# A two-layer encoder trunk on eight cores: a new order of work for all engines, and three weight remainders moved from VectorE to GpSimd

## Chip, cores and metric

One Trainium2 chip, all 8 of its cores. Each core runs the same program on its own 128 rows (tokens) of the output and on what comes before them. The metric is the device time of the slowest core in microseconds (us), as the median of the timed runs.

## What is computed

Two layers over a sequence of 1024 tokens with 1024 features, in float32. Layer 0 has two mixers beside each other, A (chunks of 64 tokens, 9-chunk band, learned relative bias) and B (forgetting attention over all earlier tokens); layer 1 is a sliding window of 128 tokens with 16 query heads over 2 key heads, rotary positions and sinks.

```python
def layer_ab(x, norm_g, w_in, rel_bias, f_bias, w_out):
    h = rms_norm(x, norm_g)
    proj = h @ w_in
    qa, ka, va, qb, kb, vb, f_logit, gate = split_cols(
        proj, [W_A, W_A, W_A, W_B, W_B, W_B, N_HEADS_B, W_A + W_B])
...
    y = jnp.concatenate([ya.reshape(b, s, W_A), yb.reshape(b, s, W_B)], axis=-1)
    y = y * jax.nn.silu(gate)
    return x + y @ w_out

def layer_c(x, norm_g, w_in, sinks, w_out):
    h = rms_norm(x, norm_g)
    proj = h @ w_in
    q, k, v, gate = split_cols(proj, [W_QC, W_KVC, W_KVC, W_QC])
...
    y = sliding_window_sink_gqa(q, k, v, sinks).reshape(b, s, W_QC)
    y = y * jax.nn.silu(gate)
    return x + y @ w_out
```

`reference` applies `layer_ab`, then `layer_c`, then a last `rms_norm`.

## The kernel before

**Numbers in two parts.** Each float32 operand of a product is kept as a leading part (`HI`, rounded to fp32r) and a remainder (`LO`, the operand minus its leading part). A product is three matmuls: `TERMS = ((HI, HI), (HI, LO), (LO, HI))`. For a weight block the sync engine (SP) loads the raw numbers (`load.n`, L608), ScalarE copies out the leading part (`hi.n.h`, `act_split`, L613), and VectorE or GpSimd subtracts (`lo.n.h`, `split_lo`, L618). n is the number of the block, h its half; a half is 128 x 1024 numbers. The products of rows have the same two steps: ScalarE the leading part (L978, `act_hi`), VectorE the remainder (L982, `dve_lo`).

**Blocks.** Blocks 0 to 15 are layer 0's input weights: for each of four windows of four heads (kinds B, A, B, A) a V, a Q, a K and a G (gate) block, in three slots of memory. Block 16 starts the tail: 16 to 19 are the output weights of layer 0 (rows 0 and 1, 4 and 5, 6 and 7, 2 and 3 of eight), 20 the keys and values of layer 1, 21 to 28 its queries and gates, 29 to 32 its output weights. The tail has its own table of slots and a table of who makes which remainder:

```python
TAIL_LO = "PV PV VV PV PP PV PP PP PP PV PP PV PP PP PP PP PP".split()

def splits_lo(n, h):

    takes = "PP" if n < TAIL else TAIL_LO[n - TAIL]
    return "pool" if takes[h] == "P" else "vector"
```

A pair of letters is a block, a letter a half: P for GpSimd, V for VectorE. In the traces the raw output weights are `WRRAW` and their parts `WR`, the others `WRAW` and `W`.

**Attention steps.** A window w has six steps s: `scores.w.s` (TensorE, L1041, into one of two banks `S`, in two pieces), `rows.w.s` (VectorE, L1117: adds the bias, takes the row minimum into `nmpart` and `negm`), `exp.w.s` (ScalarE, L1085), `probs.w.s` (transposes on TensorE L973, parts on ScalarE L978 and VectorE L982), `values.w.s` (L1065), `added.w.s` (VectorE, L1136 or L1139), `fold.w.s` (L1079), `gated.w.s` (L1159, into `YTF` or `YTP`). `scores` needs the keys `KX` and queries `QX` of its head pair (L811 to L828). The bias tile of kind A is built by GpSimd (`bias.w.s`, L1212 to L1223) from a table that SP loads into `HK`; that of kind B is a broadcast by SP (`BIAS_B`, `BIAS_P`).

**Output of layer 0.** `y.i.ks` transposes the gated rows (i = 0 the halo tile `yTP`, i = 1 the own tile `yTF`; ks the feature blocks) and `O.n.i.ks` multiplies them by the output weights; n is a half of the columns. A word ending in :a or :b is the first or second half of a group's matmuls.

**Order.** Five strings, `TENSOR_ORDER`, `SCALAR_ORDER`, `VECTOR_ORDER`, `GPSIMD_ORDER` and `SYNC_ORDER`, hold every engine's work word by word. Each engine issues its words in that order and waits on semaphores for what a word needs; a wait holds all that stands behind it. At the start SP loads the transposed x (`x.n`), the first weights (`first.q`) and the plain rows (`rows.n`, into four buffers `XN`). The row n >= 4 waits for ScalarE's square n - 4 (`wait(sp, s_ss, n - 3)`). The first V groups need only `x` and `first`; their evacuation and the keys and queries need the row norms.

Of the kernel before, what the change touches and what calls it, by code (L numbers as in the profile page):

```python
# [158 lines left out]
probs.0.4 Q.1.1:b fold.0.3 Q.1.0:a Q.1.0:b K.1.1:a K.1.1:b K.1.0:a K.1.0:b K.1.3:a probs.0.5 values.0.4 scores.1.0
K.1.3:b K.1.2:a K.1.2:b scores.1.1 G.1.0:a scores.1.2 fold.0.4 G.1.0:b values.0.5 G.1.1:a fold.0.5 probs.1.0 G.1.1:b  # L160
V.2.6:a V.2.6:b V.2.2:a V.2.2:b values.1.0 scores.1.3 V.2.3:a V.2.3:b probs.1.1 fold.1.0 V.2.7:a V.2.7:b probs.1.2
V.2.5:a V.2.5:b values.1.1 scores.1.4 V.2.1:a scores.1.5 fold.1.1 V.2.1:b V.2.0:a V.2.0:b V.2.4:a probs.1.3 values.1.2
V.2.4:b Q.2.0:a fold.1.2 Q.2.0:b Q.2.1:a values.1.3 Q.2.1:b probs.1.4 fold.1.3 K.2.1:a K.2.1:b K.2.0:a K.2.0:b K.2.3:a
K.2.3:b values.1.4 scores.2.0 probs.1.5 fold.1.4 K.2.2:a K.2.2:b G.2.1:a values.1.5 G.2.1:b scores.2.1 probs.2.0
fold.1.5 V.3.2:a V.3.2:b G.2.0:a scores.2.2 probs.2.1 values.2.0 scores.2.3 fold.2.0 G.2.0:b V.3.4:a V.3.4:b
scores.2.4 probs.2.2 values.2.1 V.3.7:a V.3.7:b probs.2.3 fold.2.1 scores.2.5 values.2.2 V.3.6:a fold.2.2 V.3.6:b
V.3.3:a V.3.3:b values.2.3 probs.2.4 V.3.5:a V.3.5:b Q.3.0:a fold.2.3 probs.2.5 Q.3.0:b K.3.0:a values.2.4 K.3.0:b
K.3.1:a fold.2.4 K.3.1:b Q.3.1:a values.2.5 Q.3.1:b scores.3.0 K.3.3:a K.3.3:b fold.2.5 scores.3.1 probs.3.0 K.3.2:a
K.3.2:b G.3.1:a G.3.1:b G.3.0:a G.3.0:b scores.3.2 y.1.01 y.1.4567 values.3.0 scores.3.3 y.0.4567 y.0.01
O.0.1.014567:a fold.3.0 probs.3.1 O.0.1.014567:b probs.3.2 values.3.1 O.1.1.014567:a fold.3.1 scores.3.4 values.3.2  # L170
probs.3.3 fold.3.2 scores.3.5 values.3.3 O.1.1.014567:b fold.3.3 O.0.0.014567:a y.1.23 O.0.0.014567:b O.0.1.23:a
probs.3.4 O.0.1.23:b O.1.1.23:a O.1.1.23:b O.1.0.014567:a norm1.1 values.3.4 O.1.0.014567:b KV.0.1:a fold.3.4
probs.3.5 KV.0.1:b values.3.5 Q1.0.1:a fold.3.5 Q1.0.1:b y.0.23 rot.0 O.1.0.23:a O.1.0.23:b O.0.0.23:a O.0.0.23:b
rot.1 G1.0.1:a G1.0.1:b norm1.0 Q1.1.1:a Q1.1.1:b KV.0.0:a KV.0.0:b rot.2 G1.1.1:a G1.1.1:b Q1.2.1:a rot.3 Q1.2.1:b
scores1.0 scores1.1 rot.4 scores1.2 scores1.3 probs1.0 Q1.3.1:a Q1.3.1:b probs1.1 values1.0 G1.2.1:a rot.5 scores1.4
probs1.2 scores1.5 values1.1 G1.2.1:b probs1.3 probs1.4 values1.2 G1.3.1:a values1.3 scores1.6 scores1.7 y1.0123
probs1.5 values1.4 G1.3.1:b O1.0.1.0123:a O1.0.1.0123:b values1.5 probs1.6 probs1.7 O1.1.1.0123:a values1.6 y1.45
O1.1.1.0123:b values1.7 O1.0.1.45:a O1.0.1.45:b y1.67 O1.1.1.45:a O1.1.1.45:b O1.0.1.67:a O1.0.1.67:b O1.1.1.67:a
# [6 lines left out]
first.hi.4 first.hi.5 first.square.0 first.square.1 first.root.0 first.root.1 first.square.2 first.square.3 first.hi.6
first.hi.7 V.0.6 hi.1.0 first.root.2 hi.1.1 V.0.7 first.square.4 first.square.5 V.0.0 first.root.3 first.square.6
first.square.7 first.root.4 hi.2.0 V.0.1 V.0.2 V.0.3 hi.2.1 roots.0 roots.1 V.0.4 V.0.5 hi.3.0 Q.0.0 hi.3.1 Q.0.1 exps
logs roots.2 hi.4.1 K.0.0 K.0.1 hi.4.0 K.0.2 K.0.3 G.0.0 exp.0.0 G.0.1 probs.0.0 exp.0.1 exp.0.2 V.1.7 V.1.4 probs.0.1
hi.5.0 hi.6.0 probs.0.2 exp.0.3 exp.0.4 V.1.5 hi.5.1 hi.6.1 probs.0.3 V.1.2 V.1.6 V.1.3 probs.0.4 Q.1.1 Q.1.0 exp.0.5
hi.7.0 hi.7.1 K.1.1 K.1.0 K.1.3 hi.8.1 exp.1.0 hi.8.0 probs.0.5 K.1.2 G.1.0 G.1.1 V.2.6 probs.1.0 hi.9.0 V.2.2 exp.1.1  # L190
probs.1.1 exp.1.2 V.2.3 V.2.7 exp.1.3 exp.1.4 probs.1.2 hi.10.0 V.2.5 V.2.1 hi.9.1 hi.10.1 V.2.0 V.2.4 probs.1.3
probs.1.4 hi.11.1 hi.11.0 Q.2.0 exp.1.5 Q.2.1 K.2.1 K.2.0 hi.12.0 probs.1.5 exp.2.0 hi.12.1 K.2.3 K.2.2 exp.2.1 G.2.1
V.3.2 probs.2.0 probs.2.1 hi.13.1 exp.2.2 G.2.0 exp.2.3 V.3.4 probs.2.2 hi.13.0 V.3.7 exp.2.4 hi.14.1 exp.2.5
probs.2.3 hi.14.0 V.3.6 V.3.3 probs.2.4 V.3.5 Q.3.0 probs.2.5 hi.15.0 hi.15.1 K.3.0 K.3.1 Q.3.1 exp.3.0 probs.3.0
exp.3.1 hi.16.0 hi.16.1 K.3.3 hi.17.1 K.3.2 G.3.1 hi.17.0 y.1.01 y.1.4567 hi.18.0 y.0.4567 y.0.01 exp.3.2 hi.18.1
probs.3.1 G.3.0 exp.3.3 probs.3.2 hi.19.0 hi.20.0 probs.3.3 hi.19.1 exp.3.4 exp.3.5 hi.20.1 y.1.23 hi.21.0 hi.21.1
hi.22.0 probs.3.4 hi.22.1 square.1 norm1.1 rms.1 probs.3.5 KV.0.1 hi.23.0 y.0.23 hi.23.1 rot.0 hi.24.1 hi.24.0 rot.1
hi.25.0 G1.0.1 norm1.0 square.0 rms.0 hi.25.1 hi.26.0 KV.0.0 hi.26.1 G1.1.1 rot.2 rot.3 hi.27.0 hi.27.1 hi.28.0 exp1.0
rot.4 exp1.1 probs1.0 hi.29.0 hi.28.1 exp1.2 probs1.1 hi.29.1 exp1.3 rot.5 probs1.2 exp1.4 hi.30.0 probs1.3 G1.2.1
# [7 lines left out]
first.lo.1 first.lo.2 first.weigh.3 first.weigh.4 first.lo.3 first.weigh.5 first.lo.4 first.lo.5 first.weigh.6
first.stats.0 first.stats.1 first.weigh.7 first.lo.6 halves first.lo.7 first.stats.2 V.0.6 V.0.7 first.stats.3 V.0.0
first.stats.4 V.0.1 V.0.2 V.0.3 V.0.4 V.0.5 Q.0.0 Q.0.1 forget logs K.0.0 cumulate scan K.0.1 K.0.2 K.0.3 rows.0.0
G.0.0 rows.0.1 G.0.1 probs.0.0 added.0.0 rows.0.2 V.1.7 gated.0.0 probs.0.1 rows.0.3 added.0.1 gated.0.1 rows.0.4  # L210
probs.0.2 added.0.2 gated.0.2 V.1.4 rows.0.5 V.1.5 probs.0.3 V.1.2 added.0.3 V.1.6 V.1.3 Q.1.1 gated.0.3 probs.0.4
Q.1.0 K.1.1 K.1.0 rows.1.0 K.1.3 added.0.4 rows.1.1 probs.0.5 gated.0.4 added.0.5 K.1.2 rows.1.2 gated.0.5 G.1.0 G.1.1
probs.1.0 added.1.0 V.2.6 V.2.2 gated.1.0 probs.1.1 V.2.3 rows.1.3 rows.1.4 added.1.1 V.2.7 probs.1.2 gated.1.1 V.2.5
V.2.1 V.2.0 added.1.2 gated.1.2 V.2.4 probs.1.3 rows.1.5 added.1.3 Q.2.0 Q.2.1 K.2.1 K.2.0 probs.1.4 gated.1.3
added.1.4 rows.2.0 gated.1.4 probs.1.5 K.2.3 K.2.2 added.1.5 rows.2.1 gated.1.5 probs.2.0 rows.2.2 G.2.1 added.2.0
rows.2.3 probs.2.1 gated.2.0 V.3.2 probs.2.2 rows.2.4 added.2.1 gated.2.1 G.2.0 V.3.4 rows.2.5 added.2.2 V.3.7
gated.2.2 probs.2.3 probs.2.4 added.2.3 V.3.6 V.3.3 V.3.5 gated.2.3 Q.3.0 probs.2.5 added.2.4 gated.2.4 K.3.0 K.3.1
added.2.5 rows.3.0 Q.3.1 gated.2.5 rows.3.1 probs.3.0 K.3.3 K.3.2 lo.16.1 lo.17.1 rows.3.2 y.1.01 y.1.4567 G.3.1
added.3.0 y.0.4567 y.0.01 lo.18.0 lo.18.1 probs.3.1 gated.3.0 G.3.0 rows.3.3 added.3.1 probs.3.2 gated.3.1 rows.3.4
added.3.2 gated.3.2 probs.3.3 O.0.1.014567 rows.3.5 added.3.3 gated.3.3 y.1.23 O.1.1.014567 lo.19.1 O.0.0.014567  # L220
O.0.1.23 O.1.1.23 probs.3.4 lo.21.1 norm1.1 added.3.4 rms.1 gated.3.4 probs.3.5 O.1.0.014567 added.3.5 gated.3.5
KV.0.1 y.0.23 Q1.0.1 rot.0 O.1.0.23 O.0.0.23 rot.1 G1.0.1 norm1.0 Q1.1.1 rms.0 lo.25.1 KV.0.0 G1.1.1 rot.2 rot.3
# [1603 lines left out]
```

## Time and profile before

| what | us |
|---|---|
| median of 3 timed runs (lowest, highest) | 389.69 (389.28, 416.0) |
| the profiled execution, its own time | 391.21 |
| its span on the slowest core (core 0) | 389.4 |
| spans of cores 0 to 7 | 389.4, 386.5, 384.2, 386.3, 385.6, 385.5, 382.6, 388.5 |
| busy on core 0: TensorE, weight loads, VectorE, ScalarE, GpSimd | 366.0, 342.1, 230.1, 221.3, 157.0 |
| DMA, mean over the span | 142 GB/s |

PE is TensorE, DVE VectorE, ACT ScalarE, POOL GpSimd, SP the sync engine that issues the DMAs. The span is the time between the first and the last instruction of a core; the execution's own time also holds what lies around it, here 1.8 us. The granted clock of TensorE is a share of 2.4 GHz: 0.50 is 1.2 GHz.

### The profile page before, as it was taken

The page shows a single profiled execution, that of the slowest core. Times are in us where ns is not written, and L with a number is a line of the kernel's source. Part 1 is how long each engine was busy: PE and PEld are TensorE (multiplying, and loading weights), DVE is VectorE, ACT ScalarE, POOL GpSimd, SP SyncE. Part 2 cuts the span into 40 slices and gives each one's busy share as a digit, 9 for nine tenths or more (in the row PEclk, how much of TensorE's full clock was granted, in tenths as well). Part 3 has the DMA queues.
Part 4 walks back from the last instruction along what each step waited for, and adds up shares of the span by engine and source line. Part 5 has one row for each costly group of instructions (what it writes and reads, how often), then busy time and mean ns, then how long its engine had stood idle before and what let it go on. Part 6 is the DMA issues. An engine that isn't in the chain of part 4 may idle for free.

```text
span 389.4 us, 6879 instructions; the slowest of 8 cores (382.6 to 389.4 us)
## 1 busy us (share of the span) xinstructions
PE 366.0 (94%) x2534; PEld 342.1 (88%) x2534; DVE 230.1 (59%) x615; ACT 221.3 (57%) x438; POOL 157.0 (40%) x126
## 2 busy tenths in 40 slices
...
PEclk9899999999999999999999999999969999996998
...
GB/s 180 326 331 321 274 0 5 181 191 182 6 147 128 23 108 137 2 0 186 187 2 130 116 147 29 113 38 154 236 190 117 242 2 293 249 225 235 124 68 54
DMA packets 20625, 55.26 MB, mean 142 GB/s; under 512 B 5600, under 2 KB 7648, under 8 KB 20592
## 3 DMA queue, kind: packets, MB, share of 16 engines
...
q10 hardware_dynamic: 144, 0.03, 0.1%
HBM read 53.47 MB, written 0.56 MB: 139 GB/s over the span
## 4 chain that ended last, share of the span: by engine, by line
PE 57%; DVE 13%; DMA 11%; ACT 10%; issue 5%; SPq 3%; POOL 0%; DVEq 0%; ACTq 0%; POOLq 0%
PE J L707 38%; PE S L1041 6%; PE PV L1065 5%; PE T L973 5%; DMA WRAW<-in_w_in 5%; DMA XN<-in_x_rows 5%; DVE KX L815 2%; ACT QX L768 2%; DVE QX L828 2%; ACT KX L761 2%; DMA WRRAW<-in_w_out 2%; ACT W L613 2%; SPq L1636 1%; DVE J L811 1%; PE PV L1079 1%
## 5 line engine op out<-in xcount | busy, mean ns | idle before, releaser
L618 POOL TENSOR_TENSOR W<-WRAW,W 128x1024 fp32r<-128x1024 f32 x45 | 109.0, 2442 | 94.6 <-ACT W L613 93.9
L707 PE MATMUL J<-W,hT 128*128 128x256 f32 x912 | 120.0, 288 | 0.0
L707 PEld LDWEIGHTS J<-W,hT 128*128 128x128 f32 x912 | 114.1, 194 | 0.6 <-DVE hT L1585 0.2
L707 PE MATMUL J<-hT,W 128*128 128x512 f32 (+2 forms) x576 | 100.3, 330 | 0.4 <-DVE QX L828 0.3
L707 PEld LDWEIGHTS J<-hT,W 128*128 128x128 f32 x576 | 88.4, 189 | 8.5 <-DVE QX L828 1.3
L613 ACT ACTIVATE W<-WRAW 128x1024 fp32r<-128x1024 f32 x48 | 49.8, 1054 | 8.1 <-DMA WRAW<-in_w_in 8.0
L978 ACT ACTIVATE PT<-T 128x512 fp32r<-128x512 f32 (+2 forms) x56 | 24.6, 486 | 29.7 <-PE T L973 24.3
L982 DVE TENSOR_TENSOR PT<-T,PT 128x512 fp32r<-128x512 f32 (+2 forms) x56 | 28.6, 547 | 17.4 <-ACT PT L978 17.3
L761 ACT ACTIVATE KX<-J 64x512 fp32r<-64x512 f32 (+1 forms) x32 | 16.8, 524 | 33.7 <-DVE J L811 33.5
L1212 POOL COPY BIAS_A<-farc 128x256 f32<-128x256 f32 x8 | 3.2, 396 | 78.6 <-DVE negm L1117 78.5
L1085 ACT ACTIVATE L<-L,negm 128x640 f32<-128x640 f32 (+2 forms) x24 | 23.2, 969 | 18.1 <-DVE negm L1117 18.0
L1041 PE MATMUL S<-KX,QX 128*128 128x512 f32 (+2 forms) x128 | 28.5, 356 | 5.2 <-DVE nmpart L1117 3.0
L815 DVE TENSOR_TENSOR KX<-J,KX 64x512 fp32r<-64x512 f32 (+1 forms) x32 | 19.4, 606 | 22.9 <-ACT KX L761 22.7
L618 POOL TENSOR_TENSOR WR<-WRRAW,WR 128x1024 fp32r<-128x1024 f32 x11 | 26.1, 2398 | 15.8 <-ACT WR L613 15.7
L1041 PEld LDWEIGHTS S<-KX,QX 128*128 128x128 f32 x128 | 21.7, 193 | 7.3 <-DVE nmpart L1117 3.2
L828 DVE TENSOR_TENSOR QX<-J,QX 64x128 fp32r<-64x128 f32 (+2 forms) x48 | 13.8, 287 | 18.1 <-ACT QX L768 17.5
L768 ACT ACTIVATE QX<-J 64x128 fp32r<-64x128 f32 (+2 forms) x48 | 13.0, 271 | 15.5 <-DVE J L821 15.0
L973 PE MATMUL T<-identR,L 128*128 128x128 f32 x152 | 20.7, 273 | 0.2 <-ACT L L1085 0.2
L613 ACT ACTIVATE WR<-WRRAW 128x1024 fp32r<-128x1024 f32 x16 | 16.5, 1052 | 2.7 <-DMA WRRAW<-in_w_out 2.7
L973 PEld LDWEIGHTS T<-identR,L 128*128 128x128 f32 x152 | 17.0, 142 | 0.9 <-ACT L L1085 0.5
L1215 POOL TENSOR_TENSOR BIAS_A<-SMALL,HK 128x384 f32<-128x384 f32 x12 | 9.9, 827 | 17.2 <-DMA HK<-in_ext_bias 17.2
L1065 PE MATMUL PV<-PT,VB 128*128 128x256 f32 (+1 forms) x120 | 16.1, 281 | 0.0
...
## 6 DMA issues: line engine op xcount, KB each, us to landing
...
XN<-in_x_rows SPq DMA_DIRECT2D x8, 512.0 KB, 12.0
...
```

Source lines behind the costliest of these rows:

```text
L613: nc.scalar.activation(parts[HI], raw, ACT.Copy).then_inc(s_wh[h], 1)
L618: eng.tensor_tensor(parts[LO], raw, parts[HI].bitcast(F32), ALU.subtract)\
L707: mm = nc.tensor.matmul(bank_of(gr)[:, 0:width(gr)], lhsT, rhs, start=(m == 0), stop=(m == per - 1))
L761: ins = nc.scalar.activation(KX[own(h), gr.i // 2 * 2 + h, token_range(gr)], j[own(h), 0:width(gr)], ACT.Copy)
L815: ins = nc.vector.tensor_tensor(KX[other(h), head, tok], j[own(h), 0:width(gr)], KX[own(h), head, tok].bitcast(F32), ALU.subtract)
L828: ins = nc.vector.tensor_tensor(lo[rows, :], j[own(h), tokens], hi[own(h), :].bitcast(F32), ALU.subtract)
L973: mm = nc.tensor.transpose(T[use % 2][:, P * n:P * n + P], source, ident)
L978: nc.scalar.activation(out_hi, columns, ACT.Copy).then_inc(s_hi, 1)
L982: nc.vector.tensor_tensor(out_lo, columns, hi.bitcast(F32), ALU.subtract).then_inc(s_lo, 1)
L1041: mm = nc.tensor.matmul(o, queries(head, hl, i), KX[:, head, P * (k0 + j0):P * (k0 + j0 + nj)], start=((head, hl) == products[0]), stop=(( ...
L1065: mm = nc.tensor.matmul(PV[:, 2 * HD * n:2 * HD * n + 2 * rows], values, PT[c % 2][:, :, P * t + HD * n:P * t + HD * n + rows], start=(j0 ...
L1085: nc.scalar.activation(L[:, s % 2, 0:P * nk], L[:, s % 2, 0:P * nk], ACT.Exp, bias=negm[:, b, 0:1], scale=-1.0, accum_out=rs[:, b, 0:1]).t ...
```

## The change

All five orders are written anew. In `TAIL_LO` the first three pairs change, so that of the eight remainders of blocks 16 to 19 GpSimd makes six (before: three) and VectorE two (before: five). The output groups' wait is made for the later of the two y parts, since the part (0, 1) now follows the part (4, 5, 6, 7). No instruction's size changes. Since one line less stands in the file, line numbers behind it are lower by one.

```diff
@@ -152,98 +152,97 @@
 GPSIMD_ORDER = """
-lo.1.0 lo.1.1 lo.2.0 lo.2.1 lo.3.0 zeros lo.3.1 ones fold lo.4.0 lo.4.1 bias.1.0 lo.5.0 lo.5.1 bias.1.1 lo.6.0 lo.6.1
+zeros lo.1.0 lo.1.1 lo.2.0 fold lo.2.1 ones lo.3.0 lo.3.1 lo.4.0 lo.4.1 lo.5.0 lo.5.1 lo.6.0 bias.1.0 bias.1.1 lo.6.1
...
@@ -342,7 +341,7 @@
-TAIL_LO = "PV PV VV PV PP PV PP PP PP PV PP PV PP PP PP PP PP".split()
+TAIL_LO = "PP PP PV PV PP PV PP PP PP PV PP PV PP PP PP PP PP".split()
...
@@ -680,8 +679,8 @@
             elif gr.what == "O":
                 if gr.i == 0:
                     pe.wait_ge(s_blank, 1)
-                ks = LATE_K["O"] if gr.ks == LATE_K["O"] else (4, 5, 6, 7)
-                pe.wait_ge(s_lo, TUSE["y", gr.i, ks] + 1)
+                parts = [LATE_K["O"]] if gr.ks == LATE_K["O"] else [(0, 1), (4, 5, 6, 7)]
+                pe.wait_ge(s_lo, max(TUSE["y", gr.i, ks] for ks in parts) + 1)
             elif gr.what == "O1":
                 pe.wait_ge(s_lo, TUSE["y1", gr.ks] + 1)
```

**VectorE, where window 3's keys end and the output begins.** `WR_89` is block 16, `WR_83` block 17, `WR_84` block 18; `BIAS_A_142` belongs to the row pass of step 2 of window 3. Before:

```order
L815 TENSOR_TENSOR KX<-J,KX 64x352 x2
L618 TENSOR_TENSOR WR_89<-WRRAW_97,WR_89 128x1024
L618 TENSOR_TENSOR WR_83<-WRRAW_91,WR_83 128x1024
L1117 ISA L,nmpart<-S,BIAS_A_142 128x384
L1117 ISA nmpart 128x1
L1117 ISA L,negm<-S,BIAS_A_142,nmpart 128x256
L1117 ISA negm 128x1
L982 TENSOR_TENSOR yTF<-T,yTF 128x256
```

and now:

```order
L814 TENSOR_TENSOR KX<-J,KX 64x352 x2
L1135 TENSOR_REDUCE ysum<-PV 128x128
L981 TENSOR_TENSOR yTF<-T,yTF 128x512
L981 TENSOR_TENSOR yTP<-T,yTP 128x256
L1116 ISA L,nmpart<-S,BIAS_A_142 128x384
L1116 ISA nmpart 128x1
L1116 ISA L,negm<-S,BIAS_A_142,nmpart 128x256
L1116 ISA negm 128x1
L981 TENSOR_TENSOR yTF<-T,yTF 128x256
```

The two weight remainders ahead of the row pass are gone from VectorE; a sum of value halves and two y remainders stand there.

**GpSimd, from block 15 to the key block of layer 1.** `W_64` is first block 15, then block 20, `WR_85` is block 19; the four lines from L1212 to L1223 build a bias tile, `BIAS_A_142` here that of the last step of window 3. Before:

```order
L1223 MEMSET BIAS_A_141 64x64
L618 TENSOR_TENSOR WR_89<-WRRAW_97,WR_89 128x1024
L618 TENSOR_TENSOR WR_83<-WRRAW_91,WR_83 128x1024
L1731 MEMSET yTP 128x2x64
L1212 COPY BIAS_A_142<-farcp 128x256
L1215 TENSOR_TENSOR BIAS_A_142<-SMALL,HK 128x384
L1220 MEMSET BIAS_A_142 64x64
L1223 MEMSET BIAS_A_142 64x64
L618 TENSOR_TENSOR WR_85<-WRRAW_93,WR_85 128x1024
L618 TENSOR_TENSOR W_64<-WRAW_72,W_64 128x1024 x2
```

and now:

```order
L1222 MEMSET BIAS_A_141 64x64
L617 TENSOR_TENSOR WR_83<-WRRAW_91,WR_83 128x1024
L617 TENSOR_TENSOR WR_84<-WRRAW_92,WR_84 128x1024
L617 TENSOR_TENSOR WR_85<-WRRAW_93,WR_85 128x1024
L1730 MEMSET yTP 128x2x64
L617 TENSOR_TENSOR W_64<-WRAW_72,W_64 128x1024 x2
L1211 COPY BIAS_A_142<-farcp 128x256
L1214 TENSOR_TENSOR BIAS_A_142<-SMALL,HK 128x384
L1219 MEMSET BIAS_A_142 64x64
L1222 MEMSET BIAS_A_142 64x64
```

Ahead of this piece GpSimd now also makes both halves of block 16 and the first of block 17. The last bias tile of window 3 has moved behind block 19's first half and both halves of block 20.

**SP, the first loads.** `xt_5` is the last x tile, `XN` the row tiles, `WRAW_73` block 1 and `WRAW_74` block 2. Before:

```order
L1636 DMA xt_4_105<-in_xt 128x1024
L1641 DMA XN_133<-in_x_rows 128x1024
L1641 DMA XN_134<-in_x_rows 128x1024
L1641 DMA XN_135<-in_x_rows 128x1024
L1641 DMA XN_136<-in_x_rows 128x1024
L1636 DMA xt_5_106<-in_xt 128x1024
L608 DMA WRAW_73<-in_w_in 128x1024 x2
L1641 DMA XN_133<-in_x_rows 128x1024
```

and now:

```order
L1635 DMA xt_5_106<-in_xt 128x1024
L1640 DMA XN_133<-in_x_rows 128x1024
L1651 DMA HK<-in_c_square 128x320
L1640 DMA XN_134<-in_x_rows 128x1024
L1640 DMA XN_135<-in_x_rows 128x1024
L1640 DMA XN_136<-in_x_rows 128x1024
L1640 DMA XN_133<-in_x_rows 128x1024
L607 DMA WRAW_73<-in_w_in 128x1024 x2
```

The last x tile stands ahead of all row tiles, and block 1 behind the fifth row tile instead of ahead of it. Three more row tiles and block 2 follow in both.

## Rows read from the trace of the kernel before

**Rows 1.** The page: busy time of TensorE, and the clock granted in 40 slices.

```profile
PE 366.0 (94%) x2534; PEld 342.1 (88%) x2534; DVE 230.1 (59%) x615; ACT 221.3 (57%) x438; POOL 157.0 (40%) x126
...
PEclk9899999999999999999999999999969999996998
```

**Rows 2.** What TensorE waited for, core 0: us in total, times, longest.

```profile
PE S L1041 <- DVE nmpart L1117: 3.0, 1, 3.0
PE S L1041 <- DVE KX L815: 2.2, 2, 1.2
...
PE S L1327 <- DVE KX L1315: 1.2, 1, 1.2
...
PE PV L1065 <- DVE YTF L1159: 0.8, 1, 0.8
PE S L1441 <- DVE fe L1593: 0.6, 1, 0.6
```

**Rows 3.** Windows of TensorE, core 0: busy us, granted clock, DMA share, GB/s.

```profile
284.00:286.00 2.00, 0.40 (x1) 0.68 1.11 95
286.00:288.00 2.00, 2.00 (x9) 0.50 0.82 251
288.00:290.00 2.00, 2.00 (x6) 0.50 0.87 311
290.00:292.00 2.00, 2.00 (x10) 0.61 0.05 20
```

**Rows 4.** Timeline of core 0, 258 to 312: start us, us, engine, what.

```profile
280.41 4.54 DVE L618 TENSOR_TENSOR WR<-WRRAW,WR 128x1024 fp32r<-128x1024 f32 x2
284.98 0.56 DVE L1117 CUSTOM_DVE_ANT_0 L<-S,BIAS_A 128x384 f32<-128x384 f32 x1
...
281.45 2.42 POOL L618 TENSOR_TENSOR WR<-WRRAW,WR 128x1024 fp32r<-128x1024 f32 x1 [5.19 <-ACT WR L613]
...
285.60 1.44 PE L1041 MATMUL S<-KX,QX 128*128 128x384 f32 x4 [3.05 <-DVE nmpart L1117]
```

**Rows 5.** Weight remainders (line L618), core 0: duration ns min/median/max, first and last start.

```profile
L618 POOL TENSOR_TENSOR WR<-WRRAW,WR x11: 2380/2394/2418, 273.9 to 376.0; 128x1024 fp32r<-128x1024 f32 x11
L618 DVE TENSOR_TENSOR WR<-WRRAW,WR x5: 1210/1224/3396, 280.4 to 308.7; 128x1024 fp32r<-128x1024 f32 x5
```

**Rows 6.** The same timeline, later.

```profile
289.43 0.14 POOL L1223 MEMSET BIAS_A<- 64x64 f32 x1
298.65 2.38 POOL L618 TENSOR_TENSOR WR<-WRRAW,WR 128x1024 fp32r<-128x1024 f32 x1 [9.07 <-ACT WR L613]
...
292.10 2.34 PE L707 MATMUL J<-WR,yTF 128*128 128x512 f32 x9
...
302.55 0.55 DVE L1117 CUSTOM_DVE_ANT_0 L<-S,BIAS_A 128x384 f32<-128x384 f32 x1
```

**Rows 7.** Timeline of core 0, 0 to 60.

```profile
25.20 4.14 SPq L1641 DMA_DIRECT2D XN<-in_x_rows  x4
...
42.19 1.06 ACT L613 ACTIVATE W<-WRAW 128x1024 fp32r<-128x1024 f32 x1 [1.82 <-DMA WRAW<-in_w_in]
...
43.33 7.09 POOL L618 TENSOR_TENSOR W<-WRAW,W 128x1024 fp32r<-128x1024 f32 x3 [5.67 <-ACT W L613]
...
45.83 11.59 PE L707 MATMUL J<-hT,W 128*128 128x512 f32 x48
```

**Rows 8.** A window of TensorE in layer 1, core 0.

```profile
350.00:352.00 2.00, 2.00 (x11) 0.50 1.17 328
```

**Rows 9.** The two slowest cores: span and mean granted clock.

```profile
core 0: 389.4 us, clock 0.975
...
core 7: 388.5 us, clock 0.979
```

**Rows 10.** Core 7: what TensorE waited for, and its window of 276 to 300.

```profile
PE S L1041 <- DVE nmpart L1117: 3.3, 2, 2.8
...
276.00:300.00 24.00, 20.86 (x128) 0.93 0.65 186
```

More of the change, by code:

```diff
@@ L159 @@
[L159 to L178, printed above, removed]
@@ L179 @@
-O1.1.1.67:b last
+V.0.5:a V.0.5:b Q.0.0:a roots.0 Q.0.0:b Q.0.1:a Q.0.1:b roots.1 roots.2 K.0.0:a K.0.0:b K.0.1:a K.0.1:b cumulate
+K.0.2:a K.0.2:b K.0.3:a K.0.3:b G.0.0:a scores.0.0 G.0.0:b G.0.1:a G.0.1:b V.1.4:a V.1.4:b scores.0.1 probs.0.0
+scores.0.2 V.1.3:a scores.0.3 values.0.0 probs.0.1 fold.0.0 V.1.3:b V.1.7:a V.1.7:b values.0.1 V.1.6:a V.1.6:b
+probs.0.2 V.1.5:a scores.0.4 fold.0.1 V.1.5:b scores.0.5 probs.0.3 values.0.2 V.1.2:a fold.0.2 V.1.2:b Q.1.1:a Q.1.1:b
+probs.0.4 Q.1.0:a values.0.3 Q.1.0:b K.1.2:a probs.0.5 fold.0.3 K.1.2:b K.1.1:a K.1.1:b K.1.0:a values.0.4 K.1.0:b
@@ new lines @@
+G.2.1:b scores.2.2 fold.1.5 V.3.6:a V.3.6:b probs.2.1 values.2.0 G.2.0:a fold.2.0 G.2.0:b V.3.4:a scores.2.3 probs.2.2
+values.2.1 V.3.4:b scores.2.4 probs.2.3 fold.2.1 V.3.2:a values.2.2 V.3.2:b V.3.3:a scores.2.5 probs.2.4 fold.2.2
+V.3.3:b values.2.3 V.3.7:a V.3.7:b V.3.5:a V.3.5:b fold.2.3 Q.3.0:a Q.3.0:b probs.2.5 values.2.4 K.3.0:a K.3.0:b
+K.3.1:a fold.2.4 K.3.1:b values.2.5 Q.3.1:a Q.3.1:b K.3.3:a scores.3.0 K.3.3:b K.3.2:a probs.3.0 fold.2.5 K.3.2:b
+G.3.1:a scores.3.1 G.3.1:b G.3.0:a G.3.0:b y.1.4567 values.3.0 y.0.4567 scores.3.2 fold.3.0 y.1.01 y.0.01 scores.3.3
@@ L180 @@
+scores1.2 Q1.3.1:a rot.4 scores1.3 probs1.0 Q1.3.1:b G1.2.1:a scores1.4 probs1.1 values1.0 rot.5 G1.2.1:b probs1.2
+values1.1 G1.3.1:a probs1.3 scores1.5 values1.2 G1.3.1:b values1.3 probs1.4 scores1.6 scores1.7 y1.0123 values1.4
+probs1.5 probs1.6 O1.0.1.0123:a O1.0.1.0123:b values1.5 O1.1.1.0123:a values1.6 probs1.7 y1.45 O1.1.1.0123:b values1.7
+O1.0.1.45:a O1.0.1.45:b y1.67 O1.1.1.45:a O1.1.1.45:b O1.0.1.67:a O1.0.1.67:b O1.1.1.67:a O1.1.1.67:b last
 """
 SCALAR_ORDER = """
-first.hi.0 first.split.0 first.split.1 first.split.2 first.split.3 first.hi.1 first.hi.2 round.0 first.hi.3 round.1
@@ L185 @@
[L185 to L199, printed above, removed]
@@ L200 @@
-probs1.4 exp1.5 hi.31.0 hi.30.1 hi.31.1 y1.0123 probs1.5 exp1.6 G1.3.1 hi.32.0 exp1.7 probs1.6 probs1.7 hi.32.1 y1.45
-y1.67 last
+first.split.0 first.split.1 first.hi.0 first.split.2 first.split.3 first.hi.1 first.hi.2 first.hi.3 first.hi.4
+first.square.0 first.hi.5 first.hi.6 first.hi.7 first.square.1 first.square.2 first.root.0 first.root.1 first.square.3
+round.0 first.square.4 first.root.2 hi.1.0 V.0.6 V.0.7 V.0.0 hi.1.1 V.0.1 first.square.5 round.1 first.root.3
+first.square.6 first.square.7 first.root.4 hi.2.0 V.0.2 roots.0 V.0.3 hi.2.1 V.0.4 V.0.5 Q.0.0 exps Q.0.1 roots.1
@@ new lines @@
+probs.2.0 hi.12.1 hi.13.0 exp.2.1 K.2.2 probs.2.1 G.2.1 V.3.6 exp.2.2 G.2.0 hi.13.1 probs.2.2 exp.2.3 hi.14.1
+probs.2.3 V.3.4 exp.2.4 V.3.2 V.3.3 hi.14.0 exp.2.5 V.3.7 V.3.5 probs.2.4 probs.2.5 Q.3.0 hi.15.0 K.3.0 K.3.1 hi.15.1
+exp.3.0 Q.3.1 hi.16.0 hi.17.0 probs.3.0 K.3.3 hi.16.1 hi.17.1 K.3.2 G.3.1 y.1.4567 y.0.4567 exp.3.1 y.1.01 y.0.01
+hi.18.0 probs.3.1 hi.18.1 G.3.0 exp.3.2 hi.19.0 hi.19.1 probs.3.2 exp.3.3 hi.20.1 hi.20.0 probs.3.3 exp.3.4 y.1.23
+probs.3.4 exp.3.5 hi.21.0 hi.21.1 norm1.1 square.1 rms.1 probs.3.5 hi.22.0 hi.22.1 KV.0.1 hi.23.0 hi.23.1 y.0.23 rot.0
@@ L202 @@
+hi.24.0 rot.1 hi.24.1 hi.25.0 norm1.0 G1.0.1 square.0 rms.0 hi.25.1 hi.26.0 KV.0.0 hi.26.1 hi.27.1 rot.2 rot.3 hi.27.0
+G1.1.1 hi.28.1 exp1.0 hi.28.0 rot.4 probs1.0 exp1.1 hi.29.0 hi.29.1 exp1.2 probs1.1 rot.5 G1.2.1 probs1.2 exp1.3
+hi.30.0 probs1.3 exp1.4 hi.30.1 hi.31.0 probs1.4 G1.3.1 exp1.5 y1.0123 exp1.6 probs1.5 probs1.6 hi.31.1 hi.32.0
+hi.32.1 exp1.7 probs1.7 y1.45 y1.67 last
 """
 VECTOR_ORDER = """
-first.weigh.0 first.split.0 first.lo.0 first.split.1 first.split.2 first.split.3 first.weigh.1 negate first.weigh.2
@@ L207 @@
[L207 to L221, printed above, removed]
@@ L222 @@
[L222 to L226 removed]
+first.weigh.0 first.split.0 first.split.1 first.lo.0 first.weigh.1 first.split.2 first.split.3 first.weigh.2
@@ new lines @@
+first.lo.1 first.lo.2 first.weigh.3 first.weigh.4 first.lo.3 first.weigh.5 first.weigh.6 first.lo.4 negate
+first.weigh.7 first.lo.5 first.lo.6 first.lo.7 first.stats.0 first.stats.1 halves first.stats.2 V.0.6 V.0.7 V.0.0
+first.stats.3 first.stats.4 V.0.1 V.0.2 V.0.3 V.0.4 V.0.5 Q.0.0 forget Q.0.1 logs K.0.0 cumulate scan K.0.1 K.0.2
+K.0.3 rows.0.0 G.0.0 G.0.1 rows.0.1 rows.0.2 probs.0.0 added.0.0 gated.0.0 rows.0.3 probs.0.1 V.1.4 V.1.3 V.1.7 V.1.6
+added.0.1 probs.0.2 gated.0.1 rows.0.4 rows.0.5 added.0.2 gated.0.2 V.1.5 probs.0.3 V.1.2 Q.1.1 probs.0.4 added.0.3
@@ new lines @@
+gated.0.3 Q.1.0 K.1.2 K.1.1 added.0.4 gated.0.4 K.1.0 probs.0.5 K.1.3 rows.1.0 added.0.5 gated.0.5 G.1.1 V.2.7 G.1.0
+V.2.4 probs.1.0 rows.1.1 rows.1.2 added.1.0 V.2.6 probs.1.1 gated.1.0 V.2.5 rows.1.3 rows.1.4 added.1.1 V.2.3
+probs.1.2 V.2.1 gated.1.1 V.2.2 V.2.0 probs.1.3 added.1.2 gated.1.2 rows.1.5 Q.2.1 Q.2.0 added.1.3 K.2.1 K.2.0
+gated.1.3 probs.1.4 K.2.3 rows.2.0 added.1.4 probs.1.5 gated.1.4 rows.2.1 probs.2.0 added.1.5 gated.1.5 K.2.2 rows.2.2
+added.2.0 G.2.1 gated.2.0 probs.2.1 rows.2.3 added.2.1 probs.2.2 V.3.6 rows.2.4 G.2.0 gated.2.1 added.2.2 probs.2.3
```

55 lines of the change are left out of this document (36 added, 19 removed).

## The prediction

> **What bounds the kernel now.** I read the page first. TensorE (PE) is busy for 366.0 of 389.4 us and its granted clock is full but for one slice at the start and two late in the span [rows 1]. So the time is TensorE's own work plus what it idles, plus what it runs at the lower clock, and a new order can only win where one of the last two stands. The list of what TensorE waited for gives the places [rows 2]: 3.0 us once for `nmpart` (the minimum that VectorE's row pass over a score bank leaves), 2.2 us in two pieces for VectorE's `KX`, 1.2 us for the layer-1 keys (L1315), 0.8 and 0.6 us for `YTF` and `fe`. What is left is the first loads and the last norm, where every order has the same chain.
>
> The windows of TensorE show what the 3.0 us really cost [rows 3]. The engine idles up to 285.60 [rows 4], and the granted clock is 0.68, 0.50, 0.50 and 0.61 in the four windows from 284 to 292, that is 1.2 GHz for 1.3 + 2 + 2 + 1.6 = 6.8 us. TensorE resumes at 285.60, so 5.9 us of work ran at half speed: 2.9 us lost behind a wait of 3.0.
>
> The timeline of the four engines there says why [rows 4]. VectorE makes two remainders of output weights (L618), 280.41 to 284.95, and only then reads the scores (284.98); TensorE's next product into that bank starts at 285.60. The two remainders took 4.54 us. The summary by line gives 1210 ns for the fastest such instruction and 3396 for the slowest on VectorE, against 2394 on GpSimd [rows 5]: the second one began when GpSimd's own remainder (281.45 to 283.87) was under way and ended 1.1 us after it. This is not two instructions' work, it is one and a wait.
>
> On the Trainium skill's page "SBUF — State Buffer", section "SBUF: two separate sides", GpSimd and VectorE share a port pair that is locked for a whole instruction by the one that starts first when VectorE has two SBUF inputs. The 3396 ns agree with it. By that rule the change has a price too: GpSimd now holds the pair through six remainders, and each of VectorE's two could again take 3.4 us in place of 1.2. If both did and TensorE waited for all of it, the sum below would be 3.9 us higher, at 388.5; with none it would be 384.1.
>
> Which core matters: core 0 is the slowest at 389.4 us, core 7 follows with 388.5 [rows 9]. Core 7 has the same wait (2.8 of its 3.3 us), and in 276 to 300 its mean clock is 0.93, which is 0.07 x 24 = 1.7 us lost [rows 10].
>
> **The change part by part.** The sum is made against the profiled execution (391.21 us, span 389.4); the median of the three timed runs is 389.69, so I subtract the same difference there.
>
> (a) The remainders at 280 go. VectorE's row pass now follows the `KX` parts and two short `yTF`/`yTP` remainders, and GpSimd makes all four halves of the first two output blocks. TensorE then has no wait of this kind; what comes last is the evacuation of its own last key group. The two are on either side of the gate groups, so I leave 0.5 us of idle. Core 0: 3.0 + 1.2 (the longer of its `KX` waits, just ahead of this one) - 0.5 = 3.7 us gained. Core 7, whose wait there is 2.8: 2.3 gained. The bounds are 0 (another wait ends at the same time) and 4.2.
>
> (b) With it the 1.2 GHz stretch goes: 2.9 us on core 0, 1.7 on core 7. Bounds 0 and 3.4 (0.14 x 24, were it the whole dip).
>
> (c) The smaller waits between 40 and 276 us: `fe` 0.6, `YTF` 0.8, the other `KX` 1.0, together 2.4 [rows 2]. In the new TensorE order a scores step stands a half group or two further behind the keys that it needs, and the transposes of the forget gates follow an earlier `exps`. So each is covered. But an order of several hundred words leaves small waits of its own elsewhere that I can't all follow; I take half, 1.2 us, with 2.4 gained and 2.0 lost as bounds.
>
> (d) GpSimd makes three more remainders: 3 x 2.39 = 7.2 us [rows 5]. It sat idle for 9.07 us before 298.65 [rows 6], and the step that made it idle before 320 (the sink columns) is moved back behind two weight blocks, so this is hidden. But a bias tile is late next. The last step's bias of window 3 was finished at 289.57 [rows 6] and now comes after the fourth output block's first half and both halves of the key block. I count from 279, where the gate groups end: ScalarE's leading parts for the key block stand behind the third step's transposes, which TensorE reaches after two halves of output groups (2.34 each [rows 6]) and some eight pieces of about 1 us, 12.5 in all; a copy, an exponential and two leading parts are 4 more. Then 2 x 2.4 on GpSimd and 1.6 for the bias: about 302. VectorE asked for it at 302.55 in the old trace [rows 6], and will some 4 us earlier now. VectorE stalls 3 us, and behind it stand the evacuation of the first output group and a `yTF` remainder. TensorE meanwhile has 4.3 us of output products, so 0.5 us shows. Bounds 0 and 3.4.
>
> (e) VectorE keeps a half of the third block and one of the fourth. The first is waited for by an output group. 1.2 us is hidden behind scores and transposes; if it meets GpSimd's it takes 3.4, and 2.2 is at stake. One of five did so badly [rows 5]; I take 0.5. Bounds 0 and 4.4.
>
> (f) The added wait (output groups wait for the later of two y parts) costs nothing: the later part's remainder is behind one row pass, and TensorE has four score and five transpose instructions between. Bounds 0 and 0.7.
>
> (g) The start. The row tiles are loaded after all eight x tiles, and the first weight block (load 1) after the fifth row tile, which must wait for ScalarE's first square. Before, the second block landed at 42.19, ScalarE's part took 1.06, GpSimd's first remainder 2.4, and TensorE's first key group started at 45.83 [rows 7]. The bytes ahead of that block are the same but for 0.03 MB, so I take 0. Bounds: -1.0 and the rival below.
>
> (h) Layer 1: the 1.2 us wait for keys and the dip behind it (clock 0.50 at 350 [rows 8]). The second gate with its table load is moved behind the keys' ScalarE part, but the query evacuation behind two row passes and that gate. I take 0, with -3.0 and +2.0 as bounds. The last norm is as before.
>
> Core 0: -3.7 - 2.9 - 1.2 + 0.5 + 0.5 = -6.8, 382.6. Core 7: -2.3 - 1.7 - 1.2 + 1.0 = -4.2, 384.3. Core 7 is now the slowest, 5.1 below 389.4: 386.1 for the profiled execution, **384.6** for the median. Two per cent of it is 7.8 us, about what a measurement of this kernel can tell from no change; the threshold is 381.9.
>
> **The rivals.** *Only the wait goes.* A new short wait at 280 to 300 (bias of (d), lock of (e)) lasts long enough that the clock falls anyway. For: VectorE is the engine that all wait for there. Against: no wait that I can name there exceeds 1 us. Core 7 then keeps its 1.7 and pays 1.5 more: 387.8.
>
> *All goes.* Nothing new in (c), no lock in (e), and layer 1's wait and dip shrink: a further 1.2 + 1.0 + 2.5 on core 7: 379.9. For: all the waits named have longer cover now. Against: layer 1's evacuation order.
>
> *The start starves (slower than before).* Row tiles five to eight wait for squares 0 to 3, which ScalarE now makes between the last x tiles. Their issues began at 25.20 and took 4.14 us [rows 7]; the weight blocks queue behind. If the queue runs dry the second block lands later, and each us moves TensorE's first key group by one, since nothing covers it (42.19 to 45.83 is one chain). Squares 1 to 3 behind three more x tiles' parts: 3 x 1.06, and some 3 us of landing, 6 us; and an idle of this length lowers the clock as at 284: 2.9. Against the 5.1 won: 393.5. It decides from a start of the second block's load about 5 us later than 29.3. Against it: by then four row tiles and a weight block are queued, some 3 MB, and the new order holds back a row tile of 0.5 MB per square.
>
> That the change doesn't do what it says I exclude for the remainders: the order shows them moved.
>
> **How the numbers follow.** Forecast (382 to 387) 0.5; only the wait goes 0.2; all goes 0.18; starves 0.12. Range 380.0 to 390.5; it leaves out the ends of the two outer cases. Faster by over 2%: all goes and little of the forecast, 0.2. Slower by over 2% needs 397.5: 0.04. Within: 0.76.
>
> **What would show it.** Right: no wait for `nmpart` over 1 us; granted clock 1.00 from 276 to 300 on most cores; VectorE's L618 twice on output weights; key group one at 45 to 46; no TensorE wait on GpSimd's remainders. Wrong: load 2's ScalarE part later than 44 (starves); a VectorE wait for GpSimd's bias over 5 us or a clock dip at 285 to 300 (only the wait goes); spans where core 0 and 7 don't fall.

## The result, and the profile after

The changed kernel takes 379.06 us (median of 4 runs, 377.21 to 380.73) against 389.89 us of the kernel before, timed beside it: ratio 0.973 with a 95% interval of 0.966 to 0.979. It is faster, by about 10.8 us. The forecast was 384.6 us: the direction was right, the size half of what came, and the time lies 0.9 us below the range. The profiled execution took 380.73 us. One of the four timed runs of the kernel before, of 416.0 us, fell in a slower state of the chip; it counts in that median and not in the ratio.

The page of the changed kernel, core 0, first the busy times and the clock in 40 slices [rows 1]:

```profile
span 378.9 us, 6878 instructions; the slowest of 8 cores (373.1 to 378.9 us)
...
PE 362.3 (96%) x2534; PEld 338.0 (89%) x2534; DVE 224.4 (59%) x612; ACT 221.0 (58%) x438; POOL 162.6 (43%) x129
...
PEclk9999999999999999999999999999999999998997
```

Both slices with a 6 are gone: slice 30 has a 9, and slice 37, in layer 1, still an 8. TensorE has as many instructions as before, and 366.0 us of busy time became 362.3. Most of that smaller figure (2.9 of 3.7 us, by the low clock that the prediction read from 284 to 292) is work that no longer runs at the lower clock. It is not less work. Spans and mean clocks [rows 9]:

```profile
core 0: 378.9 us, clock 0.990
...
core 7: 375.4 us, clock 0.993
```

Core 0 is the slowest still in this execution. The prediction had put core 7 there. Core 7 fell by 13.1 us where 4.2 were forecast, core 0 by 10.5 where 6.8 were. Which core is the slowest changes from one execution to the next. In the 25 timed runs of the kernel before that stand beside the experiments below, each of the eight cores is the slowest at least once, and core 0 once only.

What TensorE waits for now, core 0 [rows 2]:

```profile
PE J L706 <- DVE hT L914: 2.0, 2, 1.2
PE S L1410 <- POOL IDLE L1699: 1.4, 1, 1.4
PE J L706 <- DVE WVF L637: 1.2, 1, 1.2
PE S L1040 <- DVE KX L814: 0.9, 1, 0.9
...
PE PV L1064 <- DVE YTF L1158: 0.6, 1, 0.6
...
PE S L1326 <- DVE negm L1364: 0.5, 1, 0.5
```

The 3.0 us for `nmpart`, the layer-1 wait for `KX` (L1315 before) and the 0.6 for `fe` are gone, and `KX` and `YTF` stand in the list with one wait each, both at new places behind 260 us. The first line, `hT`, belongs to the first 40 us; it was 3.7 us in two pieces before, so the largest entry of that kernel's list is one that [rows 2] did not show. The timeline of core 0 at the row pass that all hung on [rows 4], and the windows of TensorE behind it [rows 3]:

```profile
278.05 4.94 POOL L617 TENSOR_TENSOR WR<-WRRAW,WR 128x1024 fp32r<-128x1024 f32 x2
278.60 0.55 DVE L1116 CUSTOM_DVE_ANT_0 L<-S,BIAS_A 128x384 f32<-128x384 f32 x1
...
279.07 0.09 DVE L1116 DVE_READ_ACCUMULATOR2_ANT nmpart<- 128x1 f32 x1
...
279.21 1.14 PE L1040 MATMUL S<-KX,QX 128*128 128x384 f32 x4
...
280.78 2.32 PE L706 MATMUL J<-WR,yTF 128*128 128x512 f32 x9
...
283.53 1.22 DVE L617 TENSOR_TENSOR WR<-WRRAW,WR 128x1024 fp32r<-128x1024 f32 x1
```

```profile
284.00:286.00 2.00, 2.00 (x13) 1.00 1.01 260
286.00:288.00 2.00, 2.00 (x15) 1.00 0.80 252
...
350.00:352.00 2.00, 2.00 (x20) 1.00 0.40 86
```

GpSimd makes its two remainders while VectorE is free for the row pass; the matmuls into the bank start 0.05 us after `nmpart` is read out (279.07 + 0.09), and the clock is full.

To see where the 10.8 us came from I cut every core's span at four marks: TensorE's first key group, the first transposes of the y rows, the transposes of the second norm of layer 1 (`norm1.0`) and the last matmul. They are read from each core's timeline, in one execution of each kernel. The means over the 8 cores are, in us (the middle columns run from the start of one mark to the start of the next, and the last column is the end of the last matmul):

| kernel | to first keys | keys to y | y to norm | norm to last matmul | last matmul |
|---|---|---|---|---|---|
| before | 45.4 | 234.5 | 51.2 | 48.2 | 379.2 |
| after | 44.7 | 229.3 | 46.8 | 47.6 | 368.4 |

Two pieces of work cross a mark. One scores step (0.67 us) moved from ahead of the y transposes to behind them, and half a gate group (1.5 us) from ahead of `norm1.0` to behind it. With them put back the four stretches gain 0.7, 4.5, 3.5 and 2.1 us. The stretch between the y transposes and the norm, on which the prediction spent its argument, is a third of the gain.

### The profile page after: what moved, and what is told of

Same layout as the page of the kernel before. It is cut to its first block, busy times and chain, and to the rows that moved or that the text cites. A ratio compares the mean times of both kernels' runs of the same rounds, so it can differ in the third digit from the quotient of the medians.

```text
span 378.9 us, 6878 instructions; the slowest of 8 cores (373.1 to 378.9 us)
## 1 busy us (share of the span) xinstructions
PE 362.3 (96%) x2534; PEld 338.0 (89%) x2534; DVE 224.4 (59%) x612; ACT 221.0 (58%) x438; POOL 162.6 (43%) x129
## 4 chain that ended last, share of the span: by engine, by line
PE 68%; DMA 9%; ACT 8%; POOL 6%; DVE 3%; SPq 2%; issue 2%; DVEq 0%; ACTq 0%; POOLq 0%
PE J L706 50%; POOL W L617 6%; PE S L1040 5%; PE T L972 5%; PE PV L1064 5%; DMA XN<-in_x_rows 4%; DMA WRRAW<-in_w_out 3%; DMA WRAW<-in_w_in 2%; SPq L1635 1%; ACT W L612 1%; PE PV L1078 1%; ACT XN L882 1%; ACT LP L1350 1%; ACT hT L894 1%; ACT WR L612 1%
## 5 line engine op out<-in xcount | busy, mean ns | idle before, releaser
L617 POOL TENSOR_TENSOR W<-WRAW,W 128x1024 fp32r<-128x1024 f32 x45 | 107.4, 2408 | 125.8 <-ACT W L612 125.4
L706 PEld LDWEIGHTS J<-W,hT 128*128 128x128 f32 x912 | 112.9, 192 | 0.6 <-DVE SG L861 0.4
L617 POOL TENSOR_TENSOR WR<-WRRAW,WR 128x1024 fp32r<-128x1024 f32 x14 | 33.2, 2403 | 4.2 <-ACT WR L612 3.9
## 6 DMA issues: line engine op xcount, KB each, us to landing
xt<-in_xt SPq DMA_DIRECT2D x8, 512.0 KB, 10.8
```

The lines of the kernel that those rows point to most:

```text
L617: eng.tensor_tensor(parts[LO], raw, parts[HI].bitcast(F32), ALU.subtract)\
L706: mm = nc.tensor.matmul(bank_of(gr)[:, 0:width(gr)], lhsT, rhs, start=(m == 0), stop=(m == per - 1))
```

## The experiments

Each takes the old order of all five engines and puts the new one in for one stretch of the program, cut where both orders have issued the same set of words. The edited wait for the later y part is in all four. The diffs show a few words of each order, and a line of them can be a part of the kernel's line. Core spans, clocks and waits tell which waits belong to which stretch. All four were measured beside each other on one chip, where the kernel before took 390.63 us (25 runs).

**The start alone** (new order to the end of the first gate groups). The edit, in words of SP's order:

```diff
-rows.0 rows.1 rows.2 rows.3 x.7 load.1 rows.4
-rows.5 rows.6 rows.7 load.2
+x.7 rows.0 square rows.1 rows.2 rows.3 rows.4 load.1
+rows.5 rows.6 rows.7 load.2
...
```

> The kernel before with the new order only up to the end of the first gate groups (about 60 us). The two traces put TensorE's first key group 1.05 us earlier on core 0 and 0.4 us on core 7. Theory A (the stages add up, each gives what the two traces show there): 0.4 to 1.0 us faster than before, ratio 0.997 to 0.999. Theory B (the prediction's step (g), nothing at the start): 0, ratio 1.000. Rival (what is gained ahead of 60 us is given back, since the old order behind it waits for weight blocks that come no earlier): first key group 0.4 to 1.0 us earlier and the transposes of the y rows (281.15 us on core 0) no earlier.

Ratio 0.995, interval 0.993 to 0.997: about 1.9 us faster, more than either theory gave, with the end of Theory A's range (0.997) just inside the interval. The first key group starts at a mean of 45.05 us instead of 45.38. Most of the gain comes just behind it. Core 2 of the kernel before, and core 0 of this one, in windows of TensorE (stretch, its length, busy us (instructions), granted clock, DMA share, GB/s). Core 0 of the kernel before idles as core 2 does, 0.75 us up to 70 and 0.19 up to 100:

```profile
46.00:70.00 24.00, 23.24 (x111) 1.00 0.18 49
70.00:100.00 30.00, 29.84 (x230) 1.00 0.57 166
100.00:140.00 40.00, 38.99 (x297) 1.00 0.34 100
180.00:220.00 40.00, 38.91 (x227) 1.00 0.40 111
```

```profile
46.00:70.00 24.00, 24.00 (x117) 1.00 0.28 76
70.00:100.00 30.00, 30.00 (x234) 1.00 0.48 143
100.00:140.00 40.00, 38.99 (x298) 1.00 0.34 100
180.00:220.00 40.00, 38.86 (x228) 1.00 0.37 106
```

The idle of 0.7 us ahead of 70 and of 0.2 to 0.7 behind it is gone, on all 8 cores. It was the wait for `fe` (0.6), for the first exponential (0.2) and, on cores 3, 4 and 7, one of 0.4 to 0.5 for `nmpart`. The stretch from the keys to the y rows is 233.0 us on the mean instead of 234.5. The y transposes start 1.9 us earlier. So the rival, which has the gain given back, falls, and so does the "starves" case of the prediction. The row tiles that wait for squares cost TensorE's first key group nothing: on core 0 of the changed kernel the second block's load is issued at 32.28 us instead of 29.38, and ScalarE still starts on that block at 41.12 instead of 42.19. The gain ahead of the first key group is small against its scatter, though. In the three kernels below, which keep the old start, single cores begin it between 44.6 and 47.1 us.

**The middle alone** (from there to the last query group of window 3). In TensorE's words:

```diff
-G.0.1:a G.0.1:b V.1.7:a scores.0.1 probs.0.0 V.1.7:b
-scores.0.2 values.0.0 V.1.4:a probs.0.1 fold.0.0
+G.0.1:a G.0.1:b V.1.4:a V.1.4:b scores.0.1 probs.0.0
+scores.0.2 V.1.3:a scores.0.3 values.0.0 probs.0.1 fold.0.0
...
```

> The kernel before with the new order only between the first gate groups and the third window's last query group (about 60 to 262 us). Theory A (the traces' stages): the stretch from the first key group to the first y transposes was 234 to 235 us and is 229 in the new kernel, so 4 to 5 us faster than before, ratio 0.987 to 0.990, and TensorE idles under 0.5 us between 46 and 262 where it idled 3.0. Theory B (the prediction's step (c), half of the small waits): 1.2 us, ratio 0.997. Rival (the earlier TensorE only waits longer at 280 us for VectorE's weight remainders, whose time is set by when GpSimd and VectorE reach them): the minimum of the row pass is waited for 3 us plus what was gained, and the time is that of before.

Ratio 0.995, interval 0.993 to 0.998: about 1.9 us, nearer to Theory B than to Theory A. Windows of core 0:

```profile
46.00:70.00 24.00, 23.26 (x110) 1.00 0.15 55
...
100.00:140.00 40.00, 40.00 (x307) 1.00 0.28 95
180.00:220.00 40.00, 40.00 (x251) 1.00 0.38 121
250.00:264.00 14.00, 13.00 (x94) 1.00 0.54 172
276.00:300.00 24.00, 21.05 (x123) 0.93 0.53 175
```

Both idle microseconds of the middle (1.0 for `KX` before 140, 1.1 for `YTF` and `QX` before 220) are gone on every core, and one of 1.0 for `KX` is there anew on every core at 250 to 264, where the new order ends and the old one goes on. In the changed kernel a wait there stands on core 0 alone (0.9 us). So the seam takes back about half of the idle that the middle gives, and a stretch's worth depends on what follows it. The rival is refuted: the wait for `nmpart` stays, at 2.8 to 3.0 us, and does not grow by what was won ahead of it.

**The output of layer 0 alone** (last keys of window 3 to the first keys of layer 1), the moved remainders in it; the last two lines are words of VectorE's order:

```diff
-TAIL_LO = "PV PV VV PV PP PV PP PP PP PV PP PV PP PP PP PP PP".split()
+TAIL_LO = "PP PP PV PV PP PV PP PP PP PV PP PV PP PP PP PP PP".split()
...
-K.3.2 lo.16.1 lo.17.1 rows.3.2 y.1.01 y.1.4567
+K.3.2 added.3.0 y.1.4567 y.0.4567 rows.3.2 y.1.01 y.0.01
```

> The kernel before with the new order only from the last keys of window 3 to the first keys of layer 1 (about 262 to 335 us), the move of the three weight remainders to GpSimd among it. Theory A (the traces' stages): 4 to 5 us faster, ratio 0.987 to 0.990; no wait over 1 us for the minimum of the row pass, and TensorE's granted clock 1.00 from 276 to 300. Theory B (the prediction's steps (a), (b), (d) and (e)): 3.0 to 5.6 us by core, ratio 0.986 to 0.992, so the same reading and no way to tell from A. Rival (only the wait goes): the clock still falls between 284 and 300, 2 to 3 us, ratio 0.993.

Ratio 0.991, interval 0.988 to 0.995: 3.4 us faster, within Theory B and short of Theory A's 4 to 5 us, which the interval does not shut out. Wait and low clock go together. The windows of core 0:

```profile
100.00:140.00 40.00, 38.99 (x297) 1.00 0.35 100
...
276.00:300.00 24.00, 23.54 (x147) 1.00 0.55 177
335.00:352.00 17.00, 14.43 (x115) 1.00 0.83 262
```

On 8 of 8 cores the clock is 1.00 from 276 to 300, where it was 0.93 on seven and 0.86 on one, and no wait there but 0.4 us for `yTF` and, on one core, 0.8 for `YTF` is left. The mean stretch from y to the norm is 4.5 us shorter, 3.7 once the crossing work is put back. The rival "only the wait goes" is refuted. Whether the three moved remainders would do it in the old order, or the new order with the remainders on VectorE, was not tried: this experiment has both edits. What the trace shows is that the remainders stood ahead of the row pass and no longer do.

The port that GpSimd and VectorE share shows itself in this kernel. On core 0:

```profile
282.49 4.77 POOL L617 TENSOR_TENSOR WR<-WRRAW,WR 128x1024 fp32r<-128x1024 f32 x2
...
286.73 1.61 DVE L617 TENSOR_TENSOR WR<-WRRAW,WR 128x1024 fp32r<-128x1024 f32 x1
288.91 2.39 POOL L617 TENSOR_TENSOR WR<-WRRAW,WR 128x1024 fp32r<-128x1024 f32 x1 [1.65 <-ACT WR L612]
292.10 1.22 DVE L617 TENSOR_TENSOR WR<-WRRAW,WR 128x1024 fp32r<-128x1024 f32 x1
```

VectorE's remainder starts 0.53 us before GpSimd's second one ends (287.26), takes 1.61 in place of 1.22 and ends 1.08 after it. A remainder that meets none takes 1.22. The Trainium skill's page "SBUF — State Buffer", section "SBUF: two separate sides", has the one that comes second wait until the whole instruction of the first is over; this trace agrees, with 0.39 us here and 2.2 in the kernel before [rows 5]. In the changed kernel both remainders of output weights are of that kind: the one at 283.53 lies in a pause of GpSimd (282.99 to 286.11), the one at 290.27 in the next. VectorE's remainder of a layer-1 block is not:

```profile
303.90 2.37 POOL L617 TENSOR_TENSOR W<-WRAW,W 128x1024 fp32r<-128x1024 f32 x1 [5.31 <-ACT W L612]
...
305.57 1.78 DVE L617 TENSOR_TENSOR W<-WRAW,W 128x1024 fp32r<-128x1024 f32 x1
```

It takes 1.8 us on all eight cores, 0.6 more than alone, and TensorE has no wait there.

**Layer 1 alone** (from its first keys on), in TensorE's words:

```diff
-KV.0.0:b rot.2 G1.1.1:a G1.1.1:b Q1.2.1:a rot.3 Q1.2.1:b
-scores1.0 scores1.1 rot.4 scores1.2 scores1.3 probs1.0 Q1.3.1:a
+KV.0.0:b G1.1.1:a G1.1.1:b rot.2 rot.3 Q1.2.1:a Q1.2.1:b
+scores1.0 scores1.1 scores1.2 Q1.3.1:a rot.4 scores1.3 probs1.0
...
```

> The kernel before with the new order only from the first keys of layer 1 on (about 335 us). Theory A (the traces' stages): the stretch from the second norm's transposes to the last matmul was 49.06 us on core 0 and 49.31 on core 7 and is 48.61 and 47.21 with 1.5 us more work in it, so 2 to 3.6 us faster, ratio 0.991 to 0.995. Theory B (the prediction's step (h), nothing): 0, ratio 1.000. Rival (the gain in layer 1 comes only from what lies ahead of it, the other order of the loads and of the clock): TensorE's low-clock stretch at 350 us stays and the time is within 0.5 us of before.

Ratio 0.995, interval 0.992 to 0.998: 1.9 us faster, the lower end of Theory A. The stretch from the norm to the last matmul is 45.9 us on the mean (48.2 before), and 45.7 to 46.3 on all eight cores, where it was 47.0 to 49.3. What went is a row of the list of waits. Core 2 of the kernel before:

```profile
PE S L1327 <- DVE KX L1315: 1.0, 1, 1.0
...
335.00:352.00 17.00, 15.41 (x115) 0.90 0.81 269
```

and core 2 of this one:

```profile
PE S L1327 <- DVE negm L1365: 0.5, 1, 0.5
...
335.00:352.00 17.00, 15.93 (x129) 1.00 1.00 284
```

The 1.0 to 1.2 us for `KX` are replaced by a wait of 0.5 for `negm`, and the granted clock from 335 to 352 is 1.00 on 8 of 8 cores, where it was 0.81 to 1.00 (mean 0.91). A clock 0.09 lower for 17 us is 1.5 us. In the kernel with the new output alone it stays low (0.80 to 1.00), so it does not follow from what lies ahead, and the rival is refuted. Not all of the gain needs the clock: cores 4 and 6 of the kernel before kept 1.00 there and took 47.0 and 47.2 us, still 1.1 to 1.3 more than the mean here. A collision at the port is gone too. VectorE's last weight remainder took 3.3 us on cores 1, 2, 5 and 6 of the kernel before and takes 1.2 on all eight here, and core 6 of the kernel before had TensorE wait 0.9 us for it. In the changed kernel the clock is full there on six cores only:

```profile
335.00:352.00 17.00, 16.20 (x123) 0.90 0.83 260
```

That is core 0; core 3 has 0.90 too. Both took 48.6 to 48.7 us from the norm to the last matmul, where the other six took 47.1 to 47.3. So the new order of this stretch makes the low clock rarer and does not rule it out.

**The sum.** The four ratios leave 0.50, 0.49, 0.86 and 0.49 per cent, 2.3 together; the whole change gives 2.7 with an interval of 2.1 to 3.4. These agree within their intervals. By the marks, which average over the cores, the mean last matmul is 2.1, 1.7, 3.2 and 1.6 us earlier, 8.5 together, and 10.8 in the changed kernel. The mean span of the cores over the timed runs behind the ratios points the same way (8.0 us together, and 11.7 in the changed kernel, which was timed in another session). So the four stretches alone give some 2.3 us less than the whole. The difference lies between the keys and the y rows. About one us is the seam's wait in the second experiment. Another 0.6 is idle ahead of their own stretch that the third and fourth experiments had more of than the kernel before (0.24 and 0.36 us on the mean of the cores; these waits vary between executions). The rest, 0.8, has no wait that explains it.

One thing stays open. From the keys to the y rows the mean stretch is 4.5 us shorter once the scores step is put back, and 3.2 of that is idle that went (3.4 before, 0.1 after). Without TensorE's idle the stretch is 231.1 us before, 230.5 and 230.6 in the first two experiments, and 229.9 after, with the same matmuls in it. So 1.2 us were won where the trace shows TensorE busy. The third experiment, whose middle is the old one, has 231.6, half a us more than before. It is not that TensorE changes from one kind of work to another less often: in the records of that stretch it does so 134 times before, in the first experiment too, and 138 times in the changed kernel.

## Why the prediction fell short

- **(a) The wait at 280 goes.** Right, on all cores, and the 3.0 us with it. What is left behind is a short wait for `yTF` (0.4) and the `KX` wait of 0.9 on core 0, earlier.
- **(b) The clock behind it.** Right: 1.00 from 276 to 300 on 8 cores, in the changed kernel and in the third experiment. (a) to (e) gave 4.4 us for core 0 without the `KX` wait, 3.0 for core 7; the stretch gave 3.9 and 4.0. For core 0 some luck is in that: (a) and (b) alone gave 5.4, 1.5 too much, and (d) and (e) took off 1.0 that never came. For core 7 (a) and (b) gave 4.0, and 4.0 came.
- **(c) The smaller waits, half of them, 1.2 us.** This is the step that failed most. The stretch from the keys to the y rows gave 5.2 us on core 7, where 1.2 was forecast, and 3.5 on core 0, where it was 2.4 with the `KX` wait of (a). Two errors are in it. The size of the pool was too small: [rows 2] listed the longest waits of core 0, and I took three of them, 2.4 us in all, where windows over 46 to 276 us show an idle of 3.2 us on the mean of the cores (3.0 to 3.5). And the discount of one half stood on a doubt, not on a row: nearly all of the idle went, down to 0.3 us. A further 1.2 us came that no wait explains, and its cause is open.
- **(d) The last bias tile.** The place was right and the price was not. VectorE waits for it, as said, but for 1.86 us and not 3 (1.4 to 1.9 by core), at 298.62:

```profile
298.62 0.56 DVE L1116 CUSTOM_DVE_ANT_0 L<-S,BIAS_A 128x384 f32<-128x384 f32 x1 [1.86 <-POOL BIAS_A L1222]
```

  No idle of TensorE stands behind it in the list of its waits: 0 in place of 0.5.
- **(e) The port.** Neither of the two remainders that the term was about meets GpSimd in the changed kernel, so 0 in place of 0.5 (core 0) and 1.0 with (d) on core 7. A third one, of a layer-1 block, does, and TensorE pays nothing. The collision itself is seen there (0.6 us), in the third experiment (0.4 us) and before [rows 5]. "One of five" was core 0's count: on four other cores of the kernel before a second remainder, in layer 1, took 3.3 us.
- **(f)** 0, as said; the small `yTF` wait is one of 0.4 us.
- **(g) The start.** The first key group came 1.05 us earlier on core 0, at the bound of -1.0 and not at 0, 0.4 on core 7 and 0.7 on the mean; the waits behind it are (c)'s; the rival of a starved start is refuted by the first experiment.
- **(h) Layer 1.** I had both rows, the 1.2 us wait and the clock of 0.50 at 350 [rows 8], and took 0 because two edits pointed in opposite directions. The measured gain is 1.9 us by the ratio and 2.2 by the marks of the fourth experiment, and 3.6 on core 7 of the changed kernel. This is the second failed step: a wait and a stretch at the lower clock that both stood in its rows were put at nothing. What ties the two together there is open.
- **The rival "all goes"**, 379.9 with a chance of 0.18, was the nearest case: it had (c) in full, no lock, and 2.5 us for layer 1. It had no term for the 0.7 us of the start and the 1.2 us that no wait explains, so that it came within 0.9 us of the time is in part luck. It was given too small a chance, and the range, which left its end out, stopped just above what came.
- **Core 7 as the slowest** came from the smaller wait there at 280. Its gains in the middle (5.2) and in layer 1 (3.6) were larger than core 0's (3.5 and 2.0), so core 0 stayed slowest. Core 0's part of that is the `KX` wait of 0.9 us and the low clock in layer 1. The step was weak from the start: the sum was carried from 6.8 to 5.1 us on the order of two cores in one execution, and that order does not last.
